# Stick-breaking attention in a two-layer trunk: rows taken in pairs of a long and a short one, with pair buffers and a new order of the filling work

**Profile.** The page is one execution under the profiler, slowest core; times in us unless marked ns, Lnnn a source line. Parts: engine busy times, 40 slices in busy tenths (PEclk is TensorE's granted clock), DMA queues, the critical chain, the costliest instruction groups (busy, mean ns, idle before and its releaser), DMA issues.

```text
span 2813.2 us, 53673 instructions; the slowest of 8 cores (2794.7 to 2813.2 us)
## 1 busy us (share of the span) xinstructions
PE 2456.6 (87%) x16080; PEld 1394.1 (50%) x16080; DVE 1686.4 (60%) x2097; ACT 1193.0 (42%) x2495; POOL 1143.8 (41%) x1010
## 2 busy tenths in 40 slices
PE   4688999979899987999898999957899898998967
PEld 2443384444338444555445655634455544565643
DVE  0345762365566136455458888757555457878868
ACT  1532041343204134466415565546566505555533
POOL 2334103312410331233208778761133306878860
PEclk9799999999999998999998999979999999999989
DMA  9951934265193437342266787688531095788766
GB/s 173 195 69 16 217 114 68 61 224 114 16 232 108 65 65 223 73 54 24 54 194 107 110 112 110 103 158 223 142 54 24 3 245 91 112 104 116 111 125 217
DMA packets 511663, 325.01 MB, mean 116 GB/s; under 512 B 377864, under 2 KB 461832, under 8 KB 511390
## 3 DMA queue, kind: packets, MB, share of 16 engines
q1 hardware_dynamic: 334464, 241.33, 33.9%
q0 software_dynamic: 176928, 80.26, 24.6%
HBM read 263.37 MB, written 67.11 MB: 117 GB/s over the span
## 4 chain that ended last, share of the span: by engine, by line
PE 60%; DMA 14%; issue 8%; DVE 8%; ACT 6%; POOL 2%; SPq 1%; DVEq 0%; ACTq 0%; POOLq 0%
PE bank L805 18%; PE bank L1179 11%; PE bank L957 5%; PE bank L1015 4%; PE bank L1165 4%; PE bank L1196 4%; PE bank L876 4%; PE bank L1214 4%; DMA arena<-x 4%; DMA arena<-xs_scratch 3%; DMA xs_scratch<-arena 2%; DMA wr<-ada_w 2%; DVE tt L1707 1%; PE bank L1002 1%; PE bank L794 1%
## 5 line engine op out<-in xcount | busy, mean ns | idle before, releaser
L805 PE MATMUL bank<-hT,wr 128*128 128x512 bf16 x3072 | 699.7, 385 | 10.6 <-DMA arena<-pool_w 7.6
L1826 DVE TENSOR_TENSOR_SCAN arena<-arena,bank 128x2048 f32<-128x2048 f32 (+15 forms) x256 | 607.9, 2407 | 168.0 <-ACT arena L1501 167.5
L957 PE MATMUL bank<-ow,yT 128*128 128x512 bf16 x2048 | 470.5, 387 | 22.5 <-DVE tt L1707 21.8
L805 PEld LDWEIGHTS bank<-hT,wr 128*128 128x128 bf16 x3072 | 303.1, 99 | 371.8 <-issue 33.8
L1179 PE MATMUL bank<-hT,wr 128*128 128x512 bf16 x1536 | 416.3, 399 | 52.5 <-DVE arena L1818 52.5
L1501 ACT ACTIVATE arena<-bank 128x512 f32<-128x512 f32 (+3 forms) x640 | 324.2, 538 | 267.1 <-POOL xt L707 89.8
L707 POOL TENSOR_TENSOR xt<-arena 128x1536 bf16<-128x1536 f32 (+15 forms) x171 | 341.9, 2001 | 138.7 <-DVE arena L1826 71.6
L957 PEld LDWEIGHTS bank<-ow,yT 128*128 128x128 bf16 x2048 | 202.1, 100 | 273.6 <-issue 60.0
L1196 PE MATMUL bank<-arena 128*128 128x512 bf16 (+3 forms) x640 | 230.6, 373 | 28.4 <-ACT arena L1501 22.8
L1179 PEld LDWEIGHTS bank<-hT,wr 128*128 128x128 bf16 x1536 | 145.0, 102 | 192.6 <-issue 84.9
L707 POOL TENSOR_TENSOR g<-arena 128x1792 bf16<-128x1792 f32 (+7 forms) x85 | 169.3, 1992 | 72.8 <-DVE arena L1826 42.9
(11 more groups left out here) (159 smaller groups left out, 3473.3 us busy)
## 6 DMA issues: line engine op xcount, KB each, us to landing
arena<-xs_scratch SPq DMA_DIRECT2D x80, 512.0 KB, 6.4
arena<-x SPq DMA_DIRECT2D x48, 512.0 KB, 7.0
xs_scratch<-xt SPq DMA_DIRECT2D x48, 512.0 KB, 6.3
xs_scratch<-arena SPq DMA_DIRECT2D x48, 512.0 KB, 5.7
xt<-xs_scratch SPq DMA_DIRECT2D x48, 512.0 KB, 5.9
wr<-even_in_w POOLq DMA_DIRECT2D x40, 512.0 KB, 7.6
wr<-odd_in_w POOLq DMA_DIRECT2D x80, 256.0 KB, 6.8
wr<-ada_w POOLq DMA_DIRECT2D x24, 512.0 KB, 19.1
```

The source lines that it names most:

```text
L805: mm = e.matmul(pb[:, :], w[:, kc, :], self.hT[:, kc, tg * 512:(tg + 1) * 512], start=(kc == 0), stop=(kc == 7))
L957: mm = e.matmul(self.banks[obanks[n % nb]][:, :], self.yT[:, j, i * 128:(i + 1) * 128], self.ow[:, j, dh * 512:(dh + 1) * 512], start=(j = ...
L1826: e.tensor_tensor_scan(row, row, bass.AP(one.tensor, one.offset, [[512, 128], [0, L]]), 1.0, op0=ALU.mult, op1=ALU.mult).then_inc(s.d_P, 1)
```

**Old kernel.**

| | us |
|---|---|
| profiled execution, device time | 2814.8 |
| its span on the core shown (core 5) | 2813.2 |
| the eight cores' spans | 2794.7 to 2813.2 |
| median of the 2 runs shown (2811.74 and 2879.46) | 2845.6 |
| TensorE busy | 2456.6 (87%) |
| VectorE busy | 1686.4 (60%) |
| ScalarE busy | 1193.0 (42%) |
| GpSimd busy | 1143.8 (41%) |

**Reference program.**

```python
def stick_breaking(q, k, v):
    for i in range(S // 128):
        q0, q1 = i * 128, (i + 1) * 128
        z = einsum('bthd,bshd->bhts', q[:, q0:q1], k[:, :q1]) * Dh ** -0.5
        strict = arange(q1)[None, :] < arange(q0, q1)[:, None]
        log_beta = log_sigmoid(z)
        log_1m = where(strict, log_sigmoid(-z), 0.0)
        after = cumsum(log_1m, axis=3, reverse=True) - log_1m
        w = where(strict, exp(log_beta + after), 0.0)
        out_i = einsum('bhts,bshd->bthd', w, v[:, :q1])
```

**Change tried.** A slot is now a pair: rows 15 - n and n of a head, n = 0 to 7, always 17 key blocks and five chunks. Eight slots a head, 64 a sequence.

```diff
-ORD = tuple(range(15, -1, -1))
-LEAD = 4
-PIECE_SLOT = {0: ("k", 0), 2: ("k", 1), 3: ("k", 2), 4: ("k", 3), 6: ("q", 3), 7: ("q", 2), 8: ("v", 0), 10: ("v", 1),
-              11: ("v", 2), 12: ("v", 3), 14: ("q", 1), 15: ("q", 0)}
+PRE = (("k", 0), ("k", 1), ("k", 2), ("k", 3), ("q", 3), ("q", 0))
+FILL = {0: ((1, "k", 0), (1, "k", 1)), 1: ((-1, "g", 2), (1, "k", 2)), 2: ((-1, "g", 3), (1, "k", 3)),
+        3: ((1, "q", 3), (1, "q", 0)), 4: ((1, "v", 0), (1, "v", 1)), 5: ((0, "g", 0), (1, "v", 2)),
+        6: ((0, "g", 1), (1, "v", 3)), 7: ((1, "q", 2), (1, "q", 1))}
+FILL_HEAD0 = {0: ((0, "v", 0), (0, "v", 1), (0, "v", 2)), 1: ((0, "v", 3), (0, "q", 2), (0, "q", 1)),
+              2: ((1, "k", 0), (1, "k", 1), (1, "k", 2)), 3: ((1, "k", 3), (1, "q", 3), (1, "q", 0))}
-ZBANKS = (0, 1, 2)
-NWT = 4
-OLAG = 3
+OLAG = 4
+ZBANKS = (0, 1)
+OBANKS = (4, 5, 2)
+        self.PA = [cv([S + 1], F32) for _ in range(3)]
+        self.PB = [cv([S // 2 + 1], F32) for _ in range(3)]
```

The values product now trails by four slots and has three banks (4, 5, 2) for its groups instead of two; the query-key product has two banks instead of three. There are three buffers for the long rows, three for the short ones (the latter's w lies in `junk` or in the area of the output weight), and transposed areas for three pairs. All pieces, k too, are copied by ScalarE:

```diff
@@ act_sb
-                dst = self.sqT[H % 2][:, tg * 512:(tg + 1) * 512]
+                dst = (self.sqT if kind == "q" else self.skT)[H % 2][:, tg * 512:(tg + 1) * 512]
             e.activation(dst, pb[:, :], AF.Copy).then_inc(s.a_pc, 1)
@@ dve_sb
-            e.tensor_copy(self.skT[H % 2][:, tg * 512:(tg + 1) * 512], pb[:, :]).then_inc(s.d_pc, 1)
@@ pe_sb
+        for m in range(NB + OLAG):
+            for c in range(NCH):
+                if m < NB:
+                    Z(N, c)
+                if c == 2:
+                    if m >= OLAG:
+                        Ost(N - OLAG, 0)
+                else:
+                    next(f, None)
+            for _ in f:
+                pass
+            if m >= OLAG:
+                Ost(N - OLAG, 1)
@@ sp_sb
+            e.wait_ge(s.q_w, 2 * N + 1)
+            if N >= 3:
+                e.wait_ge(s.p_sO, 2 * (N - 3) + 2)
+            e.dma_start_transpose(out=self.wT_long(N), in_=self.w[N % 3][:, 0:128 * n]).then_inc(s.wTA[N % 3], 16)
+            e.wait_ge(s.q_w, 2 * N + 2)
+            e.dma_start_transpose(out=self.wT_short(N), in_=self.w_short(N)).then_inc(s.wTB[N % 3], 16)
@@ pool_sb
-        self.wload(e, ("sqk", b, 0)); self.wload(e, ("svg", b, 0))
+        for hh in range(2):
+            self.wload(e, ("sqk", b, hh)); self.wload(e, ("svg", b, hh))
+            if n == 4 and hh < 6:
+                self.wload(e, ("sqk", b, hh + 2)); self.wload(e, ("svg", b, hh + 2))
+            if m == NB - 3:
+                e.wait_ge(s.p_sO, 2 * (NB * b + NB - 5))
+                self.owload(e, self.d["odd_out_w"][1024:2048, :], 4 + 2 * b + 1)
```

More of the change, by code:

```diff
@@ L1218, in pe_sb, with Ost @@
-        for n, k in enumerate(sorted(PIECE_SLOT)):
+        def Ost(N, short):
+            H, n = divmod(N, NP)
+            i = rows_of(N)[short]
+            Q = 4 * H + 2 * (n // 4) + short
+            o = banks[OBANKS[Q % 3]][:, (i % 4) * 128:(i % 4 + 1) * 128]
+            wT = self.wT_short(N) if short else self.wT_long(N)
+            e.wait_ge(s.wTB[N % 3] if short else s.wTA[N % 3], self.n_wT(N))
+            e.wait_ge(s.a_pc, 12 * H + self.piece_at("v", 3))
+            if Q >= 3:
+                e.wait_ge(s.d_ysb, Q - 2)
+            for j in range(i + 1):
+                mm = e.matmul(o, self.sv[H % 2][:, j, :], wT[:, j, :], start=(j == 0), stop=(j == i))
+            mm.then_inc(s.p_sO, 1)
@@ L1255, in pe_sb, with fill @@
[L1255 to L1257 removed]
+            for _ in self.pe_piece(e, b, 0, *PRE[n], banks[PRE_BANKS[n]]):
+                pass
+        def fill(m):
+            for n in FILL_AT[m]:
+                self.fill_evacuated(e, b, n - 2)
+                hh, kind, tg = FILLS[n]
+                yield from self.pe_piece(e, b, hh, kind, GT[tg] if kind == "g" else tg, banks[piece_bank(n)])
+        for m in range(NB + OLAG):
+            N = NB * b + m
+            f = fill(m)
+            for c in range(NCH):
[4 more added lines that the diff above has]
+                        Ost(N - OLAG, 0)
+                else:
+                    next(f, None)
+            for _ in f:
+                pass
+            if m >= OLAG:
+                Ost(N - OLAG, 1)
@@ L1494, in sig @@
+        def sig(N, c):
+            i, k0, w = chunks_of(N)[c]
+            L = 128 * (i + 1)
+            G = NCH * N + c
+            short = i < 8
+            P, end = (self.PB[N % 3], S // 2) if short else (self.PA[N % 3], S)
             e.wait_ge(s.p_Z, G + 1)
-            if R >= LEAD:
-                e.wait_ge(s.q_w, R - LEAD + 1)
-            if H % 8 == 0 and k == 3:
+            if N >= 3:
+                e.wait_ge(s.q_w, 2 * (N - 3) + 1 + short)
+            if N % NB < 3:
                 for q in range(2, 4):
-                    e.wait_ge(s.xst[q], self.n_tile(4 + H // 4, 12 + q))
@@ L1528, in piece_at @@
+        for n in range(6):
+            piece(0, *PRE[n], banks[PRE_BANKS[n]])
+        for m in range(NB + OLAG):
+            at = list(FILL_AT[m])
+            for c in range(NCH):
+                if m < NB:
+                    sig(NB * b + m, c)
+                if c in (1, 4) and at:
+                    evac(at.pop(0))
+            for n in at:
+                evac(n)
     def piece_at(self, kind, tg):
-        return sorted(PIECE_SLOT).index(next(k for k, v in PIECE_SLOT.items() if v == (kind, tg))) + 1
+        return PIECES.index((kind, tg)) + 1
```

378 lines of the change are left out of this document (154 added, 224 removed).

**Outcome.** Run time went down by 3.2%.

The changed kernel takes 2723.3 us (median of 11 executions, 2716.6 to 2793.3), the kernel before 2811.7 us beside it (10 executions). The ratio is 0.968, with a 95% interval of 0.966 to 0.970: 3.2% faster. The forecast was 2732. Executions in which one die ran at a lower clock are left out of every ratio here and of the medians given with the experiments.

A forecast was written before the change was run, and what follows sets the result against it. TensorE, the fullest engine, was held up by short waits on k copies and uneven rows. Heads -63.1, start -25.5, last head -6.2 and loads +12 sum to -82.8 us, from 2814.8 to 2732; likeliest range 2690 to 2758, high end 2795.

The forecast's parts named there:

- Heads: Six heads of each sequence: 45.3 us a head instead of 50.6, together -63.1 us.
- The 43.5 of TensorE's own work: In each head: TensorE's matmuls, counted from single matmul times, sum to 43.5 us, the floor of a head.
- small waits: In each head: short TensorE waits that stay, taken as 1.2 us after gated linear attention's idle time.
- two PSUM banks: Query-key chunks in two banks with k copies on ScalarE: gates' copies delay chunks, 0.6 us a head in all.
- That leaves 2.9 us: Three pair buffers: a long row's buffer is wanted after 16.3 us, its chain takes 13.4; slack 2.9, costed at nothing.
- Start: First piece to second head's first scan, six pieces ahead instead of 12: 63.3 us against 76.5 and 75.6, -25.5.
- Last head: Last head of each sequence: 57 us against 62.3 and 57.9, including the pause for the output weight's load; -6.2.
- Loads of head 1: Output product ahead of the stage: eight loads at once instead of four delay its stream, 6 us each, +12 for both sequences.
- Engines that couple: Slots: VectorE (4.95) and GpSimd (5.01) waiting for each other cost 0.4 to 0.6 us each; total 2777 to 2798, chance 0.18.
- Transfers that bind: Heads: transfer engines, occupied 38.5 us a head, have their ceiling at 0.80; head 48 us, total 2770, chance 0.10.
- Two banks and a falling clock: Heads: TensorE waits at two banks, its clock falls to 0.80; head 56.2 us, total 2874, chance 0.08.

The follow-up runs named there:

- e8: Changed kernel with all twelve pieces of head 0 ahead of its rows instead of six, none of them in its slots: 2723.3 us, ratio 0.971 to the kernel before.
- e10: Changed kernel with the last head's load of the output weight's second half cut to 64 of 1024 columns: 2702.8 us, ratio 0.964 to the kernel before.
- e9: Changed kernel with head 1's four early loads reading as many bytes in wide packets instead of 256-byte ones: 2714.8 us, ratio 0.968 to the kernel before.

**Why the prediction came out as it did.**

*Heads.* Forecast 45.3 us, measured 44.5. The 43.5 of TensorE's own work holds to 0.1 us. The two terms on top were too large: "small waits" of 1.2 us are 0.8 (1.05 idle less the second bank), and "two PSUM banks", 0.6, measured 0.25. Together with the 0.1 that is 0.84 us a head over twelve heads: the forecast's -63.1 is -73.5 in the table.

*Why the heads got faster.* Here the forecast said the k copies cost TensorE 3.8 us a head and the unevenness the rest. The direction is right and the shares don't add up: either edit alone brings most of it (4.4 of 6.1 us for the copies, 5.9 for all the rest of the change: pairs, buffers, banks, the later values product and the new places of the pieces, which no run takes apart). The copies cost much where VectorE was behind: they followed a scan without a pause (idle 0.0 before four copies) and TensorE waited 22.7 us for them; with pairs VectorE stands ready for them and they cost 0.2 us a head. The clock goes with these waits: it was 0.95 before and is 1.00 once the copies are moved, without pairs. Of the 4.4 us that is up to 2.6, an estimate: at 0.95 a head of 50.6 us has lost 5% of its matmul time.

*"That leaves 2.9 us", the slack of three pair buffers.* This step failed, although its term, nothing, was right. Its chain of 13.4 us is 12.1 in the trace (the chunks take 3.7 of the 4.4, the hand-overs inside it 0.4 of the 1.0), so the slack against the 16.8 us in which the buffer is wanted again is 4.7. And it took the chain of the longest row for that of every slot; the run with two buffers shows that a whole slot less of room costs only 0.35 us a head.

*Start.* From the first piece to the second head's first scan 63.3 us were forecast; it takes 64.0 and 64.2, -24.2 against -25.5. But only 7.5 of these us come from moving six pieces into slots (e8). The rest, some 17, is head 0 running at the new pace. The kernel before gets 9.1 of it by its k copies alone: its two heads 0 are 4.7 and 4.4 us shorter with them on ScalarE.

*Last head.* Forecast 57 for both; measured 59.1 and 53.6, together -6.5 against -6.2. The pause for the output weight was taken as 9 us less 3; e10 gives 5.7 and 2.3. One head is 2 us over the forecast and the other 3 under, and that their sum is right is luck.

*Loads of head 1.* Forecast +6 each; the product, without the 15.3 us from its end to the first scan, takes 60.2 and 58.9 instead of 55.1 and 54.0, +5.1 and +4.9. The size is right, and the measure behind it, 13 us of occupied engines, is not: e9 takes 5.5 us of it away and the time stays. The forecast had set the Trainium skill against its row here (Perfetto Trace Analysis, Identifying the Most-Contended Engine), which judges transfers by the use of HBM and not by occupation. e9 agrees with that way of judging without proving it; the 0 to 4 us which the forecast worked out by it took the 1.05 MB written and not the 2.1 MB read, and for both sequences 10 were measured.

*The sum.* -73.5 - 24.2 - 6.5 + 10.0 = -94, and the forecast had -82.8; nearly all of the difference is the heads. The spans of the slowest cores differ by 97.1, the means of the eight cores by 101.5, of which 6.7 come before the end of linear attention, where the change has no part. The forecast of 2732 was 0.3% above the median measured.

*The rivals.* Engines that couple: not at 5.01 (VectorE) and 4.96 us (GpSimd) of 5.56 a slot; they wait for each other without TensorE noticing. Transfers that bind: in one head they are occupied 0.93, above the 0.80 taken as a ceiling, at the same pace, and transposes land in 3.3 to 4.8 us:

```profile
ow<-xt SPq DMA_TRANSPOSE x32, 4.1
ow<-ow SPq DMA_TRANSPOSE x25, 3.3
ow<-junk SPq DMA_TRANSPOSE x24, 3.4
ow<-g SPq DMA_TRANSPOSE x16, 4.8
```

Two banks and a falling clock: the clock is 1.00, with two banks and TensorE idle 1.05 us a head. The rule set beside this rival, the Trainium skill's (TensorE: Matmul & The Clock Gate, A second HAM failure mode), tells of a kernel whose idling between bank groups made the clock swing; here idling of 1.05 us a head, in short waits, didn't, and a third bank changed nothing in the clock (1.00 in both).

**What to carry to other kernels.**

When an engine that doesn't bound the kernel makes the bounding one wait, look first at what small operation of the bounding engine's own stands in the slow engine's queue: moving that is one short edit and gave here 70% of what the whole change gave a head. Two cures for one wait need not add, as here, so measure each alone before paying for both. A buffer's room has to cover its turns around a period, not the longest turn each time. And a prefetch put ahead of a stage that streams its own data can take its time from that stage; here it did so in narrow and in wide packets.

**What the runs showed of the hardware that was not expected.**

- Transfer engines at an occupied share of 0.93 over a head of 44.5 us did not hold up TensorE, which was busy 43.66 us of it at a clock of 1.00.
- Head 1's loads cost the output product 5 to 6 us a sequence in packets of 256 bytes and about 5 as wide ones, while their occupation of the engines fell from 12.0 to 6.5 us (25.0 and 19.5 for all eight loads, less 13.0 for four).
- The granted clock of the uneven rows was 0.95 with TensorE waiting 22.7 us for k copies in waits of up to 3.8, and 1.00 with it waiting 8.5 us for sigmoids in waits of up to 1.6, the rows being the same.
